# A seven-slot ring, tokens scaled ahead, a re-placed front and PE additions in a hybrid retention / attention / PEER step

**Profiler page.** One profiled execution on the slowest core, in us unless ns is written; L12 is line 12 of the kernel. 1 busy time (PEld: TensorE's weight loads), 2 busy tenths in 40 slices (PEclk: granted clock), 3 DMA queues, 4 the chain that ended last, 5 costly groups with the idle time before them and its releaser, 6 DMA issues. The chain is left out here.

```text
span 3719.5 us, 30065 instructions
## 1 busy us (share of the span) xinstructions
PE 2883.9 (78%) x9022; PEld 1443.6 (39%) x9022; DVE 2304.8 (62%) x5212; ACT 1277.7 (34%) x3781; POOL 1414.8 (38%) x1215
## 2 busy tenths in 40 slices
PE   6998667526888788788877887888788778977776
PEld 2654233422444245334523452344245334522222
DVE  0213655686667657766775676567667766775555
ACT  2111211113433443434344433433343434343333
POOL 1012333333344444434443444344334334434443
PEclk9899788758999999999999999999999999999998
DMA  7645777889999999999999999999999999999998
GB/s 249 252 147 176 283 275 273 317 346 415 370 386 405 406 366 395 414 394 372 387 399 395 384 394 402 380 368 397 405 362 401 411 407 362 407 381 415 410 411 345
DMA packets 238229, 1344.83 MB, mean 362 GB/s; under 512 B 30944, under 2 KB 54112, under 8 KB 89312
## 3 DMA queue, kind: packets, MB, share of 16 engines
q0 software_dynamic: 165888, 1208.03, 81.2%
q1 hardware_dynamic: 72176, 134.86, 10.2%
HBM read 1325.11 MB, written 18.61 MB: 361 GB/s over the span
## 5 line engine op out<-in xcount | busy, mean ns | idle before, releaser
L894 PE MATMUL psum<-ring_sb,diag_sb 128*128 128x512 f32 x3696 | 1896.9, 648 | 604.0 <-ACT diag_sb L1033 603.1
L1346 DVE SCALAR_TENSOR_TENSOR ring_sb<-ring_sb,h_sb 128x1024 f32<-128x1024 f32 x1152 | 1416.1, 1230 | 1035.1 <-DMA ring_sb<-uv,expert_sb 1023.7
L528 POOL DMA_INDIRECT ring_sb<-uv,expert_sb x1152 | 1308.4, 1136 | 1754.7 <-PE psum L894 1127.0
L894 PEld LDWEIGHTS psum<-ring_sb,diag_sb 128*128 128x128 f32 x3696 | 683.8, 201 | 1600.4 <-ACT diag_sb L1033 972.6
L1025 ACT ACTIVATE weight_sb<-weight_sb 128x1 f32<-128x1 f32 x1152 | 232.5, 202 | 1890.3 <-DVE ring_sb L1346 1889.6
L687 PE MATMUL psum<-pool_sb 128*128 128x512 f32 (+1 forms) x864 | 381.7, 596 | 58.7 <-DMA pool_sb<-w_in 22.9
L1033 ACT ACTIVATE diag_sb<-ident_sb,weight_sb 128x128 f32<-128x128 f32 x924 | 370.9, 401 | 67.9 <-PE psum L894 38.2
L1027 ACT ACTIVATE weight_sb<-weight_sb,gate_sb 128x1 f32<-128x1 f32 x1152 | 339.2, 294 | 37.4
L869 PEld LDWEIGHTS psum<-front_sb,pool_sb 128*128 128x128 f32 x2304 | 296.4, 195 | 114.8 <-issue 98.7
L869 PE MATMUL psum<-front_sb,pool_sb 128*128 128x128 f32 x2304 | 297.9, 279 | 19.3 <-DMA pool_sb<-w_q 16.1
L1379 DVE SCALAR_TENSOR_TENSOR y_sb<-ring_sb,weight_sb,y_sb 128x1024 f32<-128x1024 f32 x219 | 298.4, 1363 | 1.4 <-ACT weight_sb L1027 1.4
(11 more groups left out here) (154 smaller groups left out, 1434.7 us busy)
## 6 DMA issues: line engine op xcount, KB each, us to landing
pool_sb<-w_in SPq DMA_DIRECT2D x15, 2048.0 KB, 10.3
pool_sb<-xT SPq DMA_DIRECT2D x44, 512.0 KB, 7.5
ring_sb<-uv,expert_sb POOLq DMA_INDIRECT x1152, 9.5
pool_sb<-w_q SPq DMA_DIRECT2D x16, 1024.0 KB, 8.7
front_sb<-z SPq DMA_DIRECT2D x8, 1408.0 KB, 10.4
z<-pool_sb SPq DMA_DIRECT2D x40, 256.0 KB, 4.8
pool_sb<-w_q SPq DMA_DIRECT2D x4, 2048.0 KB, 58.0
x_sb<-x SPq DMA_DIRECT2D x9, 512.0 KB, 7.2
```

What stands on the lines that cost most here:

```text
L528: eng.indirect_dma_start(out=uv[n % RING], out_offset=None, in_=dr["uv"], in_offset=bass.IndirectOffsetOnAxis(ap=expert[:, j % 2, k:k + 1] ...
L894: mm = eng.matmul(bank(b + half), diag[d % DIAGS][:, :], uv[n % RING][:, D + half * BANK:D + (half + 1) * BANK], start=first, stop=last)
L1346: eng.scalar_tensor_tensor(out=u, in0=u, scalar=1.0, in1=h[:, j % 2, :], op0=ALU.mult, op1=ALU.mult, accum_out=weight[:, k:k + 1]).then_in ...
```

**Starting point.**

| | us |
|---|---|
| median of 3 runs (3699.85 to 3709.32) | 3700.74 |
| the profiled execution | 3721.22 |
| its span | 3719.5 |
| first gather issued | 350.67 |
| first gather of tile 1 issued | 912.63 |
| first gather of tile 8 issued | 3369.47 |
| last gather issued | 3695.1 |

**Task.**

```python
h = rmsnorm(x, norm_mix);  z = h @ w_in                      # 1024 x 2816
x = x + concat(silu(g) * groupnorm(retention(z)), window_attention(z)) @ w_out
h = rmsnorm(x, norm_ffn);  q = h @ w_q                       # 8 heads x 2 sides x 128
s = q . keys;  the best 16 of 128 keys of each side, then the best 16 of their sums
eidx, gate = 16 experts per head (128 per token) and their softmax
act = gelu(sum_d h[t, d] * u_tab[eidx[t, k], d])             # k = 0..127
x = x + sum_k gate[t, k] * act[t, k] * v_tab[eidx[t, k], :]
y = rmsnorm(x, norm_final)
```

**Patch.** The ring has seven slots; the room comes from `y2` (both adders' results are now joined in `y`) and from the second half of `h`. The router makes its h in the front's own memory (`h_front`), and DVE makes h once more at the first step of each tile. The tokens of tiles 2 to 8 are loaded, scaled on POOL and stored to DRAM once, in steps 30 to 70 (`scale_tokens`, in the room of x and `gain_final`); a group loads them ready for use, and POOL has only gathers from step `G0` on. `G0` is 214, but a step there is shorter in work: 14 of the 54 groups stand before it and 40 in the steps of tile 0 (each in two halves with places of their own). PE adds all columns but one of each prompt tile (column 44, or 30 in the last tile) and four columns of tile 0; DVE adds 124 in tile 0, one step behind the dot, and the single ones after the front pieces of their step. Pieces of the front have new places, for the prompt mostly some steps later (`y` at 42, `q` at 56, `gate` at 119). Loads of constants move from SP's queue to ACT's. The two operands of the last choice have a buffer each. In the sample's loop over heads, the state product of a head stands one head earlier on PE.

```diff
-RING = 6
+RING = 7
-LAG = 2
-G0 = 112
+G0 = 214
...
 AT_PROMPT = dict(
-    ... st=25, o=26, oa=28, S=28, ... y=38, y_per=3, x1=44, ... q=50, q_per=2,
-    cand=91, sc16=93, width=103, exp_gate=104, rank=108, pick=110, gate=120)
+    ... st=26, o=27, oa=28, S=31, ... y=42, y_per=3, x_load=43, x1=50, ... q=56,
+    cand=97, sc16=98, width=108, exp_gate=109, rank=113, pick=((111, 112, 113), (115, 116, 117)), gate=119)
...
-Z_SLOTS = ((2, 5, 8, 11, 13, 15) + (18, 26, 28, 31, 37, 40) + (62, 65, 70, 73, 79, 82, 86, 90, 94, 97, 100, 103, 106, 109)
-           + tuple(G0 + 3 * i for i in range(28)))
+Z_SLOTS = (((8, 11), (15, 18), (22, 25), (29, 31), (33, 36), (40, 43))
+           + ((48, 69), (70, 138), (140, 142), (180, 182), (184, 187), (190, 193))
+           + ((197, 200), (204, 208))
+           + tuple((G0 + 3 * i, G0 + 3 * i + 1) for i in range(40)))
...
 def on_dve(n):
     j, k = divmod(n, CHOSEN)
     if j == 0:
-        return k < 100
+        return k < 124
     if j == TILES - 1:
-        return k % 8 == 6
-    return 38 <= k < 44 or (50 <= k < 84 and k % 4 == 2) or k == 90
+        return k == 30
+    return k == 44
...
 # POOL
             def gains():
-                for u in range(len(Z_LAST_OF_X)):
-                    first_g = min(g for g in range(len(Z_GROUPS)) if z_x_of(g) == u)
-                    yield 0 if u < 2 else Z_SLOTS[first_g] - 3
-                    eng.wait_ge(xT_loaded[u % 2], 16 * (u // 2 + 1))
-                    eng.tensor_tensor(hT_slots[u % 2], hT_slots[u % 2], spread(gainT[:, :], 2, P), ALU.mult)\
-                       .then_inc(hTm_ready, 1)
+                for u in range(2):
+                    yield 0
+                    eng.wait_ge(xT_loaded[u], 16)
+                    eng.tensor_tensor(hT_slots[u], hT_slots[u], spread(gainT[:, :], 2, P), ALU.mult).then_inc(hTm_ready, 1)
...
+                for i in range(TILES - 2):
+                    yield 30
+                    eng.wait_ge(xT_in[i % 2], 16 * (i // 2 + 1))
+                    eng.tensor_tensor(scaled[i % 2], scaled[i % 2], spread(gainT[:, :], 2, P), ALU.mult)\
+                       .then_inc(xT_scaled, 1)
...
 # SP
+                for u in range(2, len(Z_LAST_OF_X)):
+                    g = Z_FIRST_OF_X[u]
+                    i = Z_GROUPS[g][2] - 2
+                    yield max(Z_SLOTS[g][0] - 8, Z_SLOTS[Z_LAST_OF_X[u - 2]][1] + 1)
+                    eng.wait_ge(z_psum, Z_LAST_OF_X[u - 2] + 1)
+                    eng.wait_ge(hTm_stored[i % 2], 16 * (i // 2 + 1))
+                    eng.dma_start(hT_slots[u % 2], dr["hTm"][i]).then_inc(xT_loaded[u % 2], 16)
...
+            def scale_tokens():
+                for i in range(TILES - 2):
+                    yield 30 + 5 * i
+                    if i >= 2:
+                        eng.wait_ge(hTm_stored[i % 2], 16 * (i // 2))
+                    eng.dma_start(scaled[i % 2], dr["xT"][ORDER[i + 2]]).then_inc(xT_in[i % 2], 16)
+                    if i:
+                        store_scaled(i - 1)
...
+            def store_scaled(i):
+                eng.wait_ge(xT_scaled, i + 1)
+                eng.dma_start(dr["hTm"][i], scaled[i % 2]).then_inc(hTm_stored[i % 2], 16)
...
 # ACT
-                eng.copy(repeated, spread(rank, 2, TOPK)).then_inc(repeated_ready, 1)
+                eng.copy(repeated[1], spread(rank, 2, TOPK)).then_inc(repeated_ready, 1)
...
+            def constants():
+                yield 0
+                eng.dma_start(mode[:, :], dr["mode_tab"][1]).then_inc(mode_loaded, 16)
+                eng.dma_start(sinks[:, :], dr["sinks"].partition_broadcast(P)).then_inc(sinks_loaded, 16)
+                yield 20
...
+                yield 36
+                eng.wait_ge(zeroed, 2)
+                for r in range(2):
+                    for q in range(PAIRS):
+                        eng.dma_start(S0[64 * r:64 * r + 64, q, :, 64 * r:64 * r + 64], dr["s0"][r, :, q])\
+                           .then_inc(sample_loaded, 16)
+                yield 51
+                eng.dma_start(w_out[:, :, :], dr["w_out"].rearrange("(k p) n -> p k n", p=P)).then_inc(w_out_loaded, 16)
...
 # DVE
             def dot_choice(n):
                 if n < STEPS_ALL:
                     j, k = divmod(n, CHOSEN)
+                    if k == 0:
+                        if n:
+                            eng.wait_ge(dot_ready, n)
+                        eng.scalar_tensor_tensor(out=h[:, :], in0=x[:, :], scalar=rstd[:, 0:1], in1=gain_ffn[:, :],
+                                                 op0=ALU.mult, op1=ALU.mult).then_inc(h_kept, 1)
+                        eng.wait_ge(h_kept, j + 1)
...
-                if LAG <= n and n - LAG < STEPS_ALL and on_dve(n - LAG):
-                    add_choice(n - LAG)
+                if 0 < n <= CHOSEN and on_dve(n - 1):
+                    add_choice(n - 1)
...
+            def late_sum(n):
+                if CHOSEN <= n < STEPS_ALL and on_dve(n):
+                    add_choice(n)
```

More of the change, by code:

```diff
@@ L200 @@
 Z_LAST_OF_X = [max(g for g in range(len(Z_GROUPS)) if z_x_of(g) == u) for u in range(len(Z_GROUPS) - 10)]
+Z_FIRST_OF_X = [min(g for g in range(len(Z_GROUPS)) if z_x_of(g) == u) for u in range(len(Z_GROUPS) - 10)]
 def z_slice(n):
@@ L227, in pe_adds, with run @@
     return n - DVE_BEFORE[n]
-def run(threads, steps, first, last):
+def run(threads, steps, first, last, after=None):
     due = [next(t, None) for t in threads]
@@ L237, in run @@
                 due[i] = next(t, None)
+        if after and s >= G0:
+            after(s - G0)
     assert not any(d is not None for d in due)
@@ L252, in bank @@
             return psum[:, b * BANK:(b + n) * BANK]
+        ring = sb("ring", [P, RING * 2 * D])
         keys = sb("keys", [P, SIDES, NKEYS])
@@ L456, in program @@
         y_stored = sem("y_stored")
-        stat_slots = (y[:, :], y2[:, :], h[:, 0, :], h[:, 1, :])
+        stat_slots = (y[:, :], h[:, :], ring[:, 12288:13312], ring[:, 13312:14336])
+        scaled = [t[:, :].rearrange("p (k t) -> p k t", k=KC) for t in (x, gain_final)]
         def own_blocks(at4, q):
@@ L782, in mixer, with state @@
                 mm.then_inc(o_psum, 1)
+                def state(hh):
+                    q = hh // 2
+                    eng.wait_ge(vm_ready, hh + 1)
+                    if hh >= 2:
+                        eng.wait_ge(S_ready, hh - 1)
+                    eng.matmul(bank(5 + hh % 2), kd[:, q * P:(q + 1) * P],
+                               vm[hh % 2].rearrange("p b e -> p (b e)"), start=True, stop=True).then_inc(st_psum, 1)
+                if sample:
+                    yield at(j, "st")
+                    eng.wait_ge(pT_ready, 2)
+                    state(0)
                 for hh in range(HEADS):
@@ L852, in router @@
                         for half in range(2):
-                            yield at(j, "q") + (2 * side + half) * per // 2 if j else at(j, "q") + side
+                            yield at(j, "q") + 2 * side + half
                             if side == 0 and half == 0:
@@ L1069, in mixer, with state, own_values, own_weights @@
                 za = zs[:, Z_QA:Z_VA].rearrange("p (h e) -> p h e", e=HD)
+                def state(hh):
+                    q, r = hh // 2, hh % 2
+                    part = slice(64 * r, 64 * r + 64)
+                    eng.wait_ge(st_psum, hh + 1)
+                    dst = S0[part, q, :, part]
+                    eng.scalar_tensor_tensor(out=dst, in0=dst, scalar=mode[part, M_G + q:M_G + q + 1],
+                                             in1=bank(5 + hh % 2)[part].rearrange("p (b e) -> p b e", e=HD),
+                                             op0=ALU.mult, op1=ALU.add).then_inc(S_ready, 1)
+                def own_values(hh):
+                    if hh >= 2:
+                        eng.wait_ge(st_psum, hh - 1)
+                    eng.tensor_tensor(vm[hh % 2], spread(zs[:, Z_V + hh * HD:Z_V + (hh + 1) * HD], 1, STREAMS),
+                                      spread(bmask[:, :], 2, HD), ALU.mult).then_inc(vm_ready, 1)
+                def own_weights(hh):
+                    if hh >= 4:
+                        eng.wait_ge(pTm_used, hh - 3)
+                    eng.tensor_copy(own_blocks(hh % 4, 0),
+                                    pT[:, 0, hh % 2 * PAIRS + hh // 2, :].rearrange("p (b i) -> p b i", i=DEC))\
+                       .then_inc(pTm_ready, 1)
                 yield at(j, "rope", 0)
@@ L1139, in mixer @@
                     last.then_inc(masked_ready, 1)
+                    eng.wait_ge(bmask_made, 3)
+                    eng.wait_ge(z_ready, 6)
+                    own_values(0)
+                    own_values(1)
                 yield at(j, "S")
                 eng.wait_ge(o_psum, j + 1)
+                if sample:
+                    eng.wait_ge(pT_ready, 2)
+                    for hh in range(4):
+                        own_weights(hh)
                 if not sample:
@@ L1208, in mixer @@
                 steps.wait()
```

(3 more changed lines are left out.)

250 lines of the change are left out of this document (119 added, 131 removed).

**After the run.** The kernel now needs 6.3% less time.

The change takes the time from 3705.0 us (median of four runs) to 3472.2 us, also of four: a ratio of 0.937, 95% interval 0.9349 to 0.9391. The profiled execution takes 3472.8 us with a span of 3471.1; against the profiled 3721.2 of before that is 248 us less. The forecast was 198 less, 3503 us, range 3420 to 3595.

A forecast was written before the change was run, and what follows sets the result against it. Bounds named: PE's order in the prologue, a serial loop in tile 0, late slots in tiles 1 to 7. Terms -90 - 52 - 56 = -198 us put the median at 3503 us, own range 3450 to 3560, wider 3420 to 3595.

The forecast's parts named there:

- the loop in tile 0: Tile 0: POOL's wait for untreated tokens closes a serial loop through the engines; removing it, tile 0 gains 52 us.
- the slot in the prompt tiles: Tiles 1 to 7: a seventh slot hides delays of 7.4 instead of 4.9 us on PE or DVE; -8 a tile.
- Begin: Prologue: PE starts earlier because tokens and gain stand first and third in SP's queue; -6 us (0 to -9).
- State off SP: Prologue: sample state issued from ACT's queue, so SP no longer delays a w_in slice; -11 us (0 to -11).
- The small stores ahead of the w_in slice: Prologue: SP's wait and sixteen stores delay the seventh group's slice; +9 us, 0 to +17.
- the groups, the second buffer and the crowding: Prologue: groups moved off PE's path -80, last choice's buffer -2, denser DMA work and lower PE clock +10 us.
- rival (b): Tile 0 stays serial, in SP's queue instead of POOL's: 598 us there, 3591 in all; chance 0.12.
- the plain transfers: Tile 0: DMA work besides gathers, from 46.97 to 58.5 MB (158 us) with twelve more groups.
- the floor: Tiles 1 to 7: least time a tile, 327.4 us of gathers at 410 GB/s plus other transfers, 334 us.
- rival (d): More than forecast: tiles at 334, first gather at 245, tile 0 at 490, 3405 us in all; chance 0.09.
- PE's additions: Prompt tiles: 15 more additions a tile at 2.03 us, 30 us more PE work, assumed hidden by seven slots.
- Rival (c): Prompt tiles: PE is granted less clock and becomes the bound; at 0.70, 3909 us; chance 0.05.

The follow-up runs named there:

- loop_back: The changed kernel with tile 0's groups again loading untreated tokens that POOL scales between gathers: 3592.5 us (one run).
- ring6: The changed kernel with six ring slots in rotation instead of seven: 3546.3 us.
- state_on_sp: The changed kernel with the eight loads of the sample's state issued again by SP at step 12 instead of by ACT: 3492.5 us (one run).
- late_stores: The changed kernel with the sixteen small stores of the sample's keys and values moved from SP's step 35 to 39, behind a w_in slice: 3457.8 us.
- lag2: Against dve16_ring6, each of DVE's additions made two columns later, as before the change: 3566.2 us.
- dve16_ring6: The changed kernel with six slots and 16 of the 128 additions of each prompt tile on DVE: 3545.9 us.

**Why the prediction was right, and where its steps were off.**

The time lies in the forecast's own range, and the two mechanisms that carry it, the loop in tile 0 and the slot in the prompt tiles, are shown by loop_back and ring6. That the sum came so near is in part luck: misses of both signs met, within the prologue and between tile 0 and tile 1.

*Prologue, -90 forecast, -85.9 measured.* PE's busy time ahead of the first gather fell from 294.4 to 203.3 us, so the moved groups are the bulk of it. Begin: PE starts at 13.82, -3.9 for -6. State off SP: -6.1 by state_on_sp for -11. Heads loop: the rows of PE run from 144.20 to 168.5, 24.3 us against 32.6, -8.3 for -5. First gather behind the gates: 0.6 us after them (264.21 to 264.79) instead of 5.1, -4.5 for -5. The small stores ahead of the w_in slice were put at +9, +17 at most; late_stores takes out 16.9, the upper end. This is the term that was mis-sized, and its sign came: PE idle 26.83 us, far over 9. The step that chose 9 took the stores and part of a landing; the slice landed 18 us after its issue (80.64 to 98.62), with the DMA engines full. If each of these counts in full, the rest, 85.9 - 3.9 - 6.1 - 8.3 - 4.5 + 16.9 = 80 us, is left for the groups, the second buffer and the crowding (-80 - 2 + 10 = -72 forecast); these were not tried one by one.

*Tile 0, -52 forecast, -76.1 measured.* The mechanism is shown: with the loop put back tile 0 takes 609.5 us, close to the 598 of rival (b). The size was off in one term, the plain transfers: 48.98 MB, not 58.5, because the whole w_q moved into tile 1. There, with 8.4 MB and DVE's wait for the table behind them, it made 365.2 us of the 343 forecast. Tiles 0 and 1 together were forecast at 510 + 343 = 853 us and took 851.0. At the DMA share, 0.94, the 95% rate was right. Of the limit of about 358 GB/s per core in the Trainium skill ("DMA: Bandwidth & Descriptors", section "Where 436 GB/s comes from") tile 0 showed nothing with 375 GB/s, and tile 8 with 421.

*Tiles 2 to 7, -8 each forecast, -15.8 measured.* That a seventh slot hides delays on PE and DVE is shown by ring6: 9.3 us. The step that failed is the floor: "134.2 MB of gathers (128 MiB) at 410 GB/s are 327.4 us, the pace that the gathers can reach". The pace is 421 GB/s, 318.8 us, with six slots as well; 410 was what DVE's late additions left of it (lag2), and with 6.6 us for z, x and y the floor of a tile is 325, not 334. Of the 15.8 us, 9.3 are the slot; 1.1 stand between lag2 and dve16_ring6 (345.7 and 344.6), no more than the scatter; 5.3 remain between lag2 and the kernel before, where the places of the front are the main difference. By the starts of the dots they lie in columns 24 to 40 (49.1 us before, 45.5 in lag2, means of tiles 2 to 7) and 96 to 128 (87.4 and 84.6), where also the last choice has got its second buffer. These were not tried alone, so that share stays argued. The tiles and tile 0 came out near rival (d) (334 and 490); the first gather at 264.8 and tile 1 kept the time above its 3405.

*PE's additions.* Forecast: 15 more at 2.03 us, PE busy 318 us a tile, hidden. Measured: 300.5 us in tile 2 at a clock of 0.97. The group of additions there:

```profile
L942 PE MATMUL psum<-ring_sb,diag_sb 128*128 128x512 f32 x508 | 244.7, 615 | 34.9 <-ACT diag_sb L1075 34.9
```

244.7 / 127 = 1.93 us each, against 227.0 / 112 = 2.03 in the earlier trace rows: the granted clock was 0.97 here and 0.95 there, so part of the difference may be the clock, and no run parts it from the rest. The additions were not quite hidden (columns 56 to 96), and on DVE's side the expected nothing was 4.9 us in columns 40 to 56. In sum PE adding was worth 2.9 us a tile with seven slots and nothing with six.

*Tile 8, 0 forecast (bounds -3, +5), -6.8 measured.* The same failed step as the floor. The end, +1.1, was as forecast. Rival (c) did not come: the clock is 0.92 in tile 1 and 0.96 to 0.98 in tiles 2 to 7.

**What to carry to other kernels.**

The rate of the quietest stretch is not yet a ceiling: with the same six slots tile 8 moved 410 GB/s where DVE added late (lag2) and 420 where it did not, so ask first which buffers are held late there, and by whom. The DMA share gave no warning: it read 1.00 at 410 GB/s before and 1.01 at 421 after. A transfer that moves to another stretch takes its cost along, so the sum over both stretches is a better forecast than either. When a queue takes on a wait for data, look at the load that stands behind it: one reordering of sixteen small stores was worth 17 us to the first gather, and a table load behind 8.4 MB held DVE, and with it the gathers, for 37.4 us.

**What the runs showed of the hardware.**

Five, six and seven gathers of 1 MB in flight moved 410, 420 and 421 GB/s in tile 8, with landings of 7.9, 10.1 and 12.6 us: from six to seven only the landing grows, and the rate stands. Behind 8.4 MB issued at once on SP's queue a table load issued 46 us later (796.40) landed at 809.12; DVE, whose next instruction needed it, stood 37.4 us while seven gathered columns lay ready, and with no new gathers the DMA engines fell to a share of 0.44 (164 GB/s) between 800 and 820 us.
